# Local attention with heads paired over the key groups, values stationary and the result feature-major

## The edit

The columns of the query projection, the rows of the output weights and the sinks are reordered on the host, so that head j of key group 0 and head j of key group 1 share the two halves of the partitions. Keys are transposed once, with both key heads side by side. In the values step the values (64 columns) are stationary and the probabilities of two heads of one key head (256 columns) move; the two key heads write partitions 0 to 63 and 64 to 127 of one bank, so the result has features on the partitions, and `attention_t` goes. The reciprocals, four columns with queries on the partitions, are spread over 64 columns each by a copy on VectorE, transposed on TensorE (two transposes a group), copied from PSUM by ScalarE, and multiplied into the result by VectorE. The split of the result becomes one operation on ScalarE and one on VectorE, and the wait for it moves from the scores of the linear attention to the block `swao0`.

```diff
-            for g in range(2):
-                for i in range(TT):
-                    last = nc.tensor.transpose(PS[:, 3, (2 * g + i) * P:(2 * g + i + 1) * P],
-                                               KD[:, i, g * P:(g + 1) * P], ident)
+            for i in range(TT):
+                last = nc.tensor.transpose(PS[:, 3, i * P:(i + 1) * P], KD[:, i, 0:P], ident)
 ...
             def values(n):
 ...
-                for hh in range(HG):
-                    for st in range(i + 1):
-                        last = mm(PS[:, 3, hh * HD:(hh + 1) * HD], PTS[:, n % 2, hh, st * P:(st + 1) * P],
-                                  KVRAW[:, st, P + kv * HD:P + (kv + 1) * HD], start=(st == 0), stop=(st == i))
+                for st in range(i + 1):
+                    for kv in range(2):
+                        mm(PS[kv * HD:(kv + 1) * HD, 3, 0:2 * P], KVRAW[:, st, P + kv * HD:P + (kv + 1) * HD],
+                           PTS[:, n % 2, kv, 2 * st * P:2 * (st + 1) * P], start=(st == 0), stop=(st == i))
+                pe.wait_ge(sw_rd, n + 1)
+                for j in range(2):
+                    last = nc.tensor.transpose(PS[:, 3, (2 + j) * P:(3 + j) * P], KD[:, j, P:2 * P], ident)
                 last.then_inc(sw_o, 1)
 ...
-                pe.wait_ge(obt_hi, 4)
-                pe.wait_ge(obt_lo, 4)
                 pe.wait_ge(gla_ops, 5)
 ...
-            dense(10, {(0, 1): [attention_t]})
+            dense(10)
 ...
+                if BLOCKS[i] == "swao0":
+                    pe.wait_ge(obt_hi, 1)
+                    pe.wait_ge(obt_lo, 1)
                 dense(i)
 ...  ScalarE
+            def swa_rb(n):
+                act.wait_ge(sw_o, n + 1)
+                if n:
+                    act.wait_ge(sw_out, n)
+                fn(KTT[:, 1, :], PS[:, 3, 2 * P:4 * P], ACT.Copy).then_inc(sw_rb, 1)
 ...
             for n in range(NGRP + 1):
+                if n >= 2:
+                    swa_rb(n - 2)
                 if 0 <= n - 1:
                     swa_pt(n - 1)
 ...
-            high_t(OB2[0], obt_full, obt_hi)
+            act.wait_ge(sw_out, NGRP)
+            fn(OB2[0], OB_RAW, ACT.Copy).then_inc(obt_hi, 1)
 ...  VectorE
+            def swa_denominator(n):
+                q = n % 2
+                dve.wait_ge(sw_exp, n + 1)
+                link(v.tensor_tensor(S_DEN[q], S_SUM[q], S_ES[q], ALU.add))
+                link(v.reciprocal(S_RD[q], S_DEN[q]))
+                v.tensor_copy(KD[:, :, P:2 * P].rearrange("p j (v d) -> p j v d", v=2),
+                              S_RD[q].rearrange("p (v j) -> p j v", v=2).unsqueeze(3).broadcast_to([P, 2, 2, HD])).then_inc(sw_rd, 1)
 ...
             def swa_out(n):
 ...
-                v.tensor_tensor(SQR[:, i, g4 * HG * HD:(g4 + 1) * HG * HD].rearrange("p (a b d) -> p b a d", a=2, b=2),
-                                PS[:, 3, 0:HG * HD].rearrange("p (b a d) -> p b a d", a=2, b=2),
-                                S_RD[q].rearrange("p (b a) -> p b a", a=2).unsqueeze(3).broadcast_to([P, 2, 2, HD]),
-                                ALU.mult).then_inc(sw_out, 1)
+                dve.wait_ge(sw_rb, n + 1)
+                v.tensor_tensor(OB_RAW[:, 2 * g4:2 * g4 + 2, i * P:(i + 1) * P],
+                                PS[:, 3, 0:2 * P].rearrange("p (j t) -> p j t", j=2),
+                                KTT[:, 1, :].rearrange("p (j t) -> p j t", j=2), ALU.mult).then_inc(sw_out, 1)
 ...
                 if n < NGRP:
                     swa_mask(n)
+                if 0 <= n - 1 < NGRP:
+                    swa_denominator(n - 1)
 ...
-            rest_t(OB2, obt_full, obt_lo)
             rest(24)
+            dve.wait_ge(obt_hi, 1)
+            v.tensor_tensor(OB2[1], OB_RAW, OB2[0].bitcast(F32), ALU.subtract).then_inc(obt_lo, 1)
```

More of the change, by code:

```diff
@@ L175, in program @@
         SS = in_tail(2 * HG * SEQ).rearrange("p (b h s) -> p b h s", b=2, h=HG)
-        PTS = in_tail(2 * HG * SEQ).rearrange("p (b h s) -> p b h s", b=2, h=HG)
+        PTS = in_tail(2 * HG * SEQ).rearrange("p (b v c) -> p b v c", b=2, v=2)
         WG = in_tail(GH * GDK)
@@ L222, in program @@
         OB2 = (feature(SQ_R), feature(SQR_R))
+        OB_RAW = feature(SQR)
         OA2 = (feature(GV_R), feature(GR_R))
@@ L292, in program @@
         oat_full, oat_hi, oat_lo = sem("oat_full"), sem("oat_hi"), sem("oat_lo")
-        obt_full, obt_hi, obt_lo = sem("obt_full"), sem("obt_hi"), sem("obt_lo")
+        sw_rd, sw_rb, obt_hi, obt_lo = sem("sw_rd"), sem("sw_rb"), sem("obt_hi"), sem("obt_lo")
         sw_s, sw_masked, sw_max, sw_exp = sem("sw_s"), sem("sw_masked"), sem("sw_max"), sem("sw_exp")
@@ L655, in scores @@
                 for hh in range(HG):
[L656 to L660, removed]
+                    kv, j = hh % 2, hh // 2
+                    rows = slice(kv * HD, (kv + 1) * HD)
+                    last = mm(PS[:, 4 + kv, j * SEQ:j * SEQ + ns], qT[rows, 2 * g4 + j, i * P:(i + 1) * P],
+                              KTT[rows, 0, 0:ns], start=True, stop=True)
                 last.then_inc(sw_s, 1)
@@ L670, in probs_t @@
                     for st in range(i + 1):
-                        last = nc.tensor.transpose(PS[:, 6 + hh // 2, (2 * (hh % 2) + st) * P:(2 * (hh % 2) + st + 1) * P],
-                                                   SS[:, n % 2, hh, st * P:(st + 1) * P], ident)
+                        c = (2 * st + hh % 2) * P
+                        last = nc.tensor.transpose(PS[:, 6 + hh // 2, c:c + P], SS[:, n % 2, hh, st * P:(st + 1) * P], ident)
                 last.then_inc(sw_t, 1)
@@ L680, in values @@
                     pe.wait_ge(sw_out, n)
-                kv = g4 // 2
-                for hh in range(HG):
-                    for st in range(i + 1):
-                        last = mm(PS[:, 3, hh * HD:(hh + 1) * HD], PTS[:, n % 2, hh, st * P:(st + 1) * P],
-                                  KVRAW[:, st, P + kv * HD:P + (kv + 1) * HD], start=(st == 0), stop=(st == i))
+                for st in range(i + 1):
[5 more added lines that the diff above has]
+                    last = nc.tensor.transpose(PS[:, 3, (2 + j) * P:(3 + j) * P], KD[:, j, P:2 * P], ident)
                 last.then_inc(sw_o, 1)
@@ L703, in _ @@
                 dense(i, attention_slots(i))
-            def attention_t():
-                pe.wait_ge(sw_out, NGRP)
-                transpose16(lambda i, k: SQR[:, i, k * P:(k + 1) * P], obt_full)
             def gla_scores():
-                pe.wait_ge(obt_hi, 4)
-                pe.wait_ge(obt_lo, 4)
                 pe.wait_ge(gla_ops, 5)
@@ L994, in swa_pt @@
             def swa_pt(n):
-                i = n // (NGRP // TT)
+                w = 2 * (n // (NGRP // TT) + 1) * P
                 act.wait_ge(sw_t, n + 1)
-                fn(PTS[:, n % 2, 0:2, 0:(i + 1) * P],
-                   PS[:, 6, :].rearrange("p (h s) -> p h s", h=2)[:, :, 0:(i + 1) * P], ACT.Copy).then_inc(sw_ptA, 1)
+                fn(PTS[:, n % 2, 0, 0:w], PS[:, 6, 0:w], ACT.Copy).then_inc(sw_ptA, 1)
+            def swa_rb(n):
[3 more added lines that the diff above has]
+                fn(KTT[:, 1, :], PS[:, 3, 2 * P:4 * P], ACT.Copy).then_inc(sw_rb, 1)
             def gr_sigmoid(u):
@@ L1044, in high_t @@
                     fn(dst[:, 2 * a:2 * a + 2, :], PS[:, 4 + a, :].rearrange("p (k t) -> p k t", k=2), ACT.Copy).then_inc(done, 1)
+            swa_rb(NGRP - 1)
             act.wait_ge(gr_ready, 3)
@@ L1227, in rotate @@
                 link(v.tensor_tensor(t2, src[:, :, 1, :], s, ALU.mult))
-                for d in dst:
-                    last = v.tensor_tensor(d[:, :, 0, :], t1, t2, ALU.subtract)
-                link(last)
+                link(v.tensor_tensor(dst[:, :, 0, :], t1, t2, ALU.subtract))
                 v.tensor_tensor(t1, src[:, :, 1, :], c, ALU.mult)
                 link(v.tensor_tensor(t2, src[:, :, 0, :], s, ALU.mult))
-                for d in dst:
-                    last = v.tensor_tensor(d[:, :, 1, :], t1, t2, ALU.add)
-                last.then_inc(done, 1)
+                v.tensor_tensor(dst[:, :, 1, :], t1, t2, ALU.add).then_inc(done, 1)
                 dve.wait_ge(done, i + 1)
@@ L1241, in rotate_queries @@
                 rotate(SQ[:, i, :].rearrange("p (h x d) -> p h x d", h=QH, x=2),
-                       [SQR[:, i, :].rearrange("p (h x d) -> p h x d", h=QH, x=2)], QH, i, qrot_ready)
+                       SQR[:, i, :].rearrange("p (h x d) -> p h x d", h=QH, x=2), QH, i, qrot_ready)
             dve.wait_ge(tab_in, 16)
@@ L1309, in _ @@
                 evacuated(dve, 4 + i)
-                kd = KD[:, i, :].rearrange("p (h c x d) -> p h c x d", h=2, c=2, x=2)
                 rotate(KVRAW[:, i, 0:P].rearrange("p (h x d) -> p h x d", h=2, x=2),
-                       [kd[:, :, c] for c in range(2)], 2, i, krot_ready)
+                       KD[:, i, 0:P].rearrange("p (h x d) -> p h x d", h=2, x=2), 2, i, krot_ready)
             dve.wait_ge(z_ready, GH)
@@ L1319, in _ @@
             dve.wait_ge(kt_full, 1)
```

(31 more changed lines are left out.)

## What the kernel has to compute

```python
def swa_with_sinks(q, k, v, sinks):            # Hq = 16, Hkv = 2, group = 8, D = 64, W = 128
    ...
    scores = jnp.einsum('bnqhgd,bnkhd->bnhgqk', qb, kband).astype(jnp.float32) * (d ** -0.5)
    ...
    scores = jnp.where(valid[None, :, None, None], scores, -jnp.inf)
    m = jnp.maximum(jnp.max(scores, axis=-1, keepdims=True), sink)
    p = jnp.exp(scores - m)
    denom = jnp.sum(p, axis=-1, keepdims=True) + jnp.exp(sink - m)
    probs = (p / denom).astype(v.dtype)
    out = jnp.einsum('bnhgqk,bnkhd->bnqhgd', probs, vband)
    return out.reshape(bsz, s, SWA_Q_HEADS * d)

y_b = swa_with_sinks(q, k, v, sinks[l]) @ w_swa_out[l]
```

## Where the time went without the edit

| | before |
|---|---|
| time, median of 3 | 1212.87 us |
| profiled execution: time / span | 1214.28 us / 1212.5 us |
| granted TensorE clock, mean | 0.994 |
| TensorE busy (matmul) | 1127.9 us, 93% |
| VectorE / ScalarE / GpSimd busy | 362.9 / 267.8 / 144.2 us |
| chain that ended last: DMA / TensorE / VectorE | 46% / 45% / 5% |
| values step (line 684), 96 records | 11.6 us busy |
| transposes of queries and of the result (line 596), 32 records | 3.8 us busy |

### Its profile

The page is one execution under the profiler, slowest core; times in us unless marked ns, Lnnn a source line. Parts: engine busy times, 40 slices in busy tenths (PEclk is TensorE's granted clock), DMA queues, the critical chain, the costliest instruction groups (busy, mean ns, idle before and its releaser), DMA issues.

```text
span 1212.5 us, 17310 instructions
## 1 busy us (share of the span) xinstructions
PE 1127.9 (93%) x7218; PEld 556.6 (46%) x7218; DVE 362.9 (30%) x622; ACT 267.8 (22%) x405; POOL 144.2 (12%) x100
## 2 busy tenths in 40 slices
PE   7999999998999999999999999999999999999896
PEld 5988999984333333333333333333333333333332
DVE  6878744855121111111111111111111111111112
ACT  5465745322111111111111111111111111111112
POOL 6645443541000000000000000000000000000000
PEclk9999999998999999999999999999999999999999
DMA  8644336787989999999999999999999999999995
GB/s 293 214 171 156 107 138 246 288 311 288 429 370 428 428 426 429 425 430 428 429 428 428 430 426 431 425 432 424 432 427 429 428 429 430 426 431 425 431 425 211
DMA packets 35826, 448.14 MB, mean 370 GB/s; under 512 B 4160, under 2 KB 4288, under 8 KB 6576
## 3 DMA queue, kind: packets, MB, share of 16 engines
q1 hardware_dynamic: 34992, 445.99, 88.4%
q0 software_dynamic: 368, 1.24, 0.4%
q10 hardware_dynamic: 432, 0.42, 0.1%
HBM read 446.58 MB, written 1.05 MB: 369 GB/s over the span
## 4 chain that ended last, share of the span: by engine, by line
DMA 46%; PE 45%; DVE 5%; POOL 1%; issue 1%; ACT 1%; SPq 0%; DVEq 0%; ACTq 0%
DMA ring<-wexp 45%; PE PS L822 23%; PE PS L561 11%; PE PS L815 3%; PE PS L807 2%; POOL slot_R L489 1%; PE PS L879 1%; PE PS L684 1%; DMA EXT<-be 1%; DVE slot_R L1160 1%; PE PS L658 1%; DVE EXT L1197 1%; PE PS L874 1%; PE PS L671 0%; PE PS L596 0%
## 5 line engine op out<-in xcount | busy, mean ns | idle before, releaser
L822 PE MATMUL PS<-ring,SQ 128*64 128x512 f32 x2016 | 455.0, 596 | 61.6 <-DMA ring<-wexp 61.4
L822 PEld LDWEIGHTS PS<-ring,SQ 128*64 128x64 f32 x2016 | 138.1, 136 | 353.1 <-issue 227.5
L822 PE MATMUL PS<-ring,PTG 128*64 128x512 f32 x1024 | 226.8, 595 | 0.0
L822 PEld LDWEIGHTS PS<-ring,PTG 128*64 128x64 f32 x1024 | 70.7, 137 | 152.2 <-issue 133.2
L489 POOL TENSOR_TENSOR slot_R<-ring,slot_R 128x512 fp32r<-128x512 f32 (+1 forms) x80 | 123.6, 1578 | 97.3 <-ACT slot_R L923 97.3
L1601 DVE TENSOR_SCALAR SQ<-PS 128x512 f32<-128x512 f32 x32 | 22.1, 692 | 365.0 <-PE PS L822 365.0
L1107 ACT ACTIVATE SQ<-SQ 128x512 f32<-128x512 f32 x32 | 20.2, 630 | 502.0 <-DVE SQ L1601 502.0
L1592 DVE TENSOR_TENSOR PTG<-TAB,GR 128x128 bf16<-128x128 f32 x32 | 9.4, 293 | 333.8 <-PE PS L867 333.8
L561 PE MATMUL PS<-slot_R 128*128 128x256 f32 (+1 forms) x296 | 92.3, 312 | 0.0
L923 ACT ACTIVATE slot_R<-ring 128x2048 fp32r<-128x2048 f32 (+1 forms) x38 | 71.7, 1890 | 40.5 <-DMA ring<-wblk 21.8
L815 PE MATMUL PS<-PTG,BRW 64*128 64x512 f32 x264 | 74.2, 640 | 0.7 <-ACT PTG L1114 0.7
(11 more groups left out here) (266 smaller groups left out, 958.9 us busy)
## 6 DMA issues: line engine op xcount, KB each, us to landing
ring<-wexp SPq DMA_DIRECT2D x190, 2048.0 KB, 33.4
ring<-wblk SPq DMA_DIRECT2D x36, 1024.0 KB, 4.8
EXT<-wexp SPq DMA_DIRECT2D x2, 2048.0 KB, 8.3
BRW<-brow SPq DMA_DIRECT2D x7, 256.0 KB, 5.0
ring<-wskv SPq DMA_DIRECT2D x2, 768.0 KB, 10.2
EXT<-x SPq DMA_DIRECT2D x2, 512.0 KB, 4.5
out<-EXT SPq DMA_DIRECT2D x3, 256.0 KB, 2.0
EXT<-gfin POOLq DMA_DIRECT2D x1, 512.0 KB, 7.8
```

Of the source, the lines that this page charges most:

```text
L822: last = mm(PS[g * SLOTS:(g + 1) * SLOTS, b, :], lhsT, rhs[:, g * 512:(g + 1) * 512], start=start, stop=stop)
```

## Timing with the edit

New time over old: 1.0052, so slower.

| | before | after |
|---|---|---|
| time, median of 5 runs each | 1212.85 us (1212.63 to 1213.3) | 1219.54 us (1218.48 to 1220.2) |
| ratio, 95% interval | | 1.0052 (1.0041 to 1.0063): slower |
| profiled execution: time / span | 1214.28 / 1212.5 us | 1219.26 / 1217.5 us |
| first product of linear attention's output (lines 740 / 733) | 176.82 us | 180.88 us |
| first weight product of the experts (lines 822 / 818) | 292.05 us | 297.00 us |

The expert loop takes as long as before. Of the 5 us between the two traces 4.1 arise up to the output of the linear attention, the rest between it and the experts. (The medians are 6.7 us apart; the traced execution of the kernel before took 1.4 us more than its median.)

What follows compares the result with a forecast made beforehand. TensorE was taken to set the pace in the local attention; a gain of 4.0 to 5.0 us less 1.2 us given back made 3.3 us net, 1209.6 us, range 1207.9 to 1213.0.

Steps and rivals of the forecast that it cites:

- the give-back: Local attention's slots: shorter values step uncovers the mask-to-exponential chain by about 0.5 us in up to four; 1.2 us taken off.
- the strongest way to the other side: VectorE waits for ScalarE's reciprocal copy before masking: 0.9 us in each of eight slots, 1215.6 us; chance of slower 0.12.
- the 4.5 us of gain: Local attention on TensorE: gain of 4.0 to 5.0 us from values and key transposes, before the give-back.
- The pace: Local attention stretch: TensorE sets the pace, busy 19.92 of the 20 us from 120 to 140 us.
- the saving on TensorE: Local attention: values fall from 10.3 to 5.5 to 6.5 us, two key transposes save 0.2 us; gain 4.0 to 5.0 us.
- The 16 transposes of the reciprocal: Local attention on TensorE: 0.109 us each, even with the 16 dropped transposes of the result, 1.75 us.
- The way to the end: Behind local attention: what TensorE saves moves later stages and first weight-stream refills forward by as much; net 3.3 us.

## Looking back

### Why the prediction was wrong

**The measured outcome.** The forecast was 1209.6 us, 3.3 us faster. The change made the kernel 6.7 us slower because the scaling of each group's result on VectorE came to wait for a copy that stands behind other work in ScalarE's queue, and the mask of a later group stands behind the scaling. VectorE idled 16.1 us at that wait. Adding only this wait to the kernel before made it 6.4 us slower (1219.21 us); putting the scaling behind the mask took the changed kernel to 1214.47 us, and letting VectorE make the copy itself to 1213.77 us.

**The step that failed: the give-back.** The forecast's sum took off 1.2 us because shorter values would uncover the chain from mask to exponentials, 7.4 us long with no slack in one slot. It took that chain as of fixed length: VectorE's wait for ScalarE's copy stood in the sum at nothing. But the new wait makes the chain a loop: exponentials of one group, 1.8 us of rounding a weight block, in some turns 1.9 us of table load and sigmoid, the copy, the scaling, the mask, the next exponentials. In the kernel before, none of that queue had stood between one group's exponentials and the next group's mask. One such turn took 11.75 us; TensorE had some 9 us of work for it. From 84 to 158 us TensorE was busy 69.77 of 74 us, and before 73.92. Idling cost twice: after a stretch with 2.35 us busy of 4, the granted clock averaged 0.57 over 4 us (by that, an estimated 1.7 us of full speed), and a group's four score products took 2.08 us instead of 1.13.

The forecast did name this wait, as the strongest way to the other side: 0.9 us in each of eight slots, 7.2 us lost against 4.5 gained, 1215.6 us. The mechanism was right, and the sum of the loss was near (6.4 us for the wait alone), though it came as five waits of VectorE of up to 5.0 us. What was wrong there is the 4.5 us of gain: with TensorE idle, shorter work on it showed nothing. The kernel before with the wait alone took 1219.21 us, the whole change 1219.54.

**The pace and the saving on TensorE: right for the kernel before, with one term too small.** The forecast had TensorE set the pace through the attention. Leaving out 2.9 us of its work right behind the attention, in the kernel before, took 3.15 us off the time, so it does set the pace there. The values fell from 0.84 to 0.58 us and from 1.73 to 1.01 us a group: 10.3 to 6.4 us in all, inside the forecast of 5.5 to 6.5. The 16 transposes of the reciprocal were forecast at the rate of a long run, 0.109 us each, and took 0.14 us in pairs, 2.2 us instead of 1.75. So some 3.6 us are saved gross, not 4.0 to 5.0; when VectorE made the copies, one wait of TensorE for the spread copy, 0.8 us, was left, and the linear attention's output then began 2.6 and 2.9 us earlier than in two traces of the kernel before. So with the wait for ScalarE out of the way the attention stage did give up what TensorE saved there.

**The way to the end: right as a rule, wrong in this kernel.** The forecast assumed that the saving moves every later stage forward. With VectorE making the copy, and so the wait for ScalarE gone, the kernel was still no faster than before (ratio 1.0002, 0.9993 to 1.0012). In its trace the transfer of the expert biases took 9.05 us, against 7.81 and 8.21 in the kernel before, and VectorE waits for it in order ahead of evacuations that TensorE needs; TensorE stood 2.2 us for those, against 1.0 and 1.4 before. With that wait moved behind them in both kernels, the one with the new values was 2.6 us faster than the other (1211.69 against 1214.26 us), and 1.8 us faster than the kernel before as it was (1213.45 us). Why the transfer took longer was not tried and stays open: in the four traces with the new layout it took 8.54 to 9.05 us, in the five of the old one 7.3 to 8.21, also where two of them began it within 0.1 us of each other (9.05 and 7.40).

### What to carry to other kernels

Before moving a small step to an engine with time to spare, write down what stands ahead of it in that engine's order and what stands behind the wait in the order of the engine that will wait; here a step of 0.37 us, done once for each of eight groups, cost 6.4 us, because in some turns 3.7 us of other work stood ahead of it in ScalarE's queue and the pace-setting mask stood behind the wait. An idle share says nothing on that: from 120 to 140 us ScalarE was busy 11.45 us of 20. When a chain shows no slack, ask what a change adds to it before counting what it saves beside it, and where a gain vanishes look for the next wait in order that swallows it.

### What the runs showed of the hardware

Two of TensorE's products that write different halves of the partitions overlapped. The values of one group in the changed kernel start in pairs; the windows count the records of that line under way (the x behind TensorE's and the weight loads' busy time), two in the first 0.05 us and two more from 127.25 us on:

```profile
127.00:127.05 0.05, 0.04 (x2) 0.05 (x2) 1.00 0.00 0
127.25:127.30 0.05, 0.05 (x4) 0.03 (x2) 1.00 0.00 0
```

So 8 records of 256 columns took 1.01 us, 0.126 us each, near the 0.114 us that is half of the expert loop's 0.228 us for 512 columns, though each record has a weight load of its own. TensorEngine Tiling (Array Packing) in the Trainium skill, under "When to Use Tiling", lists this exchange (stationary and moving operands swapped, with column tiles, where the right side has 64 columns or fewer); the trace agrees with it, 1.73 us against 1.01 for a group.

The same subtraction on VectorE (32 partitions, 2048 elements) took 2.28 us when it began ahead of GpSimd's, and 3.26 us when it began 0.29 us behind it. The timelines, first of the kernel before with 24 products left out behind the attention (line 1199 at 224.96 us, GpSimd from 225.86), then of the changed kernel with the reciprocals copied by VectorE:

```profile
224.96 2.28 DVE L1199 TENSOR_TENSOR EXT<-EXT,BE 32x2048 f32<-32x2048 f32 x1
...
225.86 7.91 POOL L489 TENSOR_TENSOR slot_R<-ring,slot_R 128x512 fp32r<-128x512 f32 x4 [2.74 <-ACT slot_R L925]
```
```profile
226.20 7.86 POOL L490 TENSOR_TENSOR slot_R<-ring,slot_R 128x512 fp32r<-128x512 f32 x4 [1.64 <-ACT slot_R L919]
...
226.49 3.26 DVE L1199 TENSOR_TENSOR EXT<-EXT,BE 32x2048 f32<-32x2048 f32 x1
```

The difference of 0.98 us is about the rest of one GpSimd operation (their median in that trace is 1.3 us). SBUF — State Buffer in the Trainium skill, under "SBUF: two separate sides", says that the port these two engines share is taken whole by whichever operation starts first, where VectorE's has two inputs in SBUF; these two lines agree with it. The chain that the forecast took as fixed holds such operations too: in the kernel before, the maximum with the sink (line 1341, 128 x 4 elements) took 0.16 to 1.27 us, the longest where it began 0.03 us behind a subtraction of GpSimd's.
